# Attention stage: the first low weight half on GpSimd, norm values turned between projection halves, four slots for the split columns of w_o

**Profiler page.** The page is one execution under the profiler, slowest core; times in us unless marked ns, Lnnn a source line. Parts: engine busy times, 40 slices in busy tenths (PEclk is TensorE's granted clock), DMA queues, the critical chain, the costliest instruction groups (busy, mean ns, idle before and its releaser), DMA issues. The chain is left out here.

```text
span 1071.4 us, 18728 instructions
## 1 busy us (share of the span) xinstructions
PE 920.9 (86%) x7252; PEld 673.7 (63%) x7252; DVE 412.8 (39%) x952; ACT 285.3 (27%) x591; POOL 270.5 (25%) x423
## 2 busy tenths in 40 slices
PE   6999998985998889886599999769959998797885
PEld 5888877964555555553587878458835555454553
DVE  5256773346111111111668878653462111111114
ACT  5355653231211112110442111262322111111103
POOL 0900000013343334311043525220123442342110
PEclk8999998996999989999589999989969999999998
DMA  7512110676999999994825634315869999999956
GB/s 231 176 35 59 40 42 21 232 297 243 387 416 416 419 415 413 418 421 170 284 60 138 158 87 118 86 50 190 363 230 365 413 416 418 417 414 420 420 221 249
DMA packets 111699, 277.68 MB, mean 259 GB/s; under 512 B 34888, under 2 KB 73112, under 8 KB 86986
## 3 DMA queue, kind: packets, MB, share of 16 engines
q1 hardware_dynamic: 96054, 253.74, 62.1%
q0 software_dynamic: 11424, 17.87, 4.6%
q10 hardware_dynamic: 4132, 4.86, 1.9%
HBM read 266.25 MB, written 27.45 MB: 274 GB/s over the span
## 5 line engine op out<-in xcount | busy, mean ns | idle before, releaser
L1948 DVE COPY areaB<-ps 128x512 f32<-128x512 f32 x66 | 45.7, 692 | 362.2 <-PE ps L1931 362.2
L1914 PE MATMUL ps<-ring,areaB 128*64 128x256 f32 x640 | 157.1, 402 | 25.2 <-issue 23.5
L1915 PE MATMUL ps<-ring,areaB 128*64 128x256 f32 x640 | 157.5, 403 | 0.0
L1960 POOL DMA_INDIRECT pair_rows<-areaB,idx x66 | 67.6, 1024 | 266.8 <-DVE areaB L1948 259.3
L1914 PEld LDWEIGHTS ps<-ring,areaB 128*64 128x64 f32 x640 | 89.3, 145 | 69.7 <-issue 31.1
L1939 ACT ACTIVATE v_rows<-ps 128x256 f32<-128x256 f32 x66 | 25.3, 383 | 277.4 <-PE ps L1915 277.4
L1015 PE MATMUL ps<-conv_x_high,pw_halves 128*128 128x272 f32 x512 | 90.1, 297 | 0.3 <-DVE areaS L1219 0.3
L1915 PEld LDWEIGHTS ps<-ring,areaB 128*64 128x64 f32 x640 | 89.4, 145 | 0.0
L1955 POOL DMA_INDIRECT areaC<-h_rows,idx x66 | 68.7, 1040 | 55.8 <-issue 45.3
L1936 ACT ACTIVATE areaB<-ps 128x512 f32<-128x512 f32 x66 | 39.4, 597 | 149.1 <-PE ps L1906 149.1
L1931 PE MATMUL ps<-ring,areaB 128*64 128x512 f32 x320 | 76.1, 593 | 1.6 <-DVE areaB L1945 1.6
(11 more groups left out here) (351 smaller groups left out, 1812.7 us busy)
## 6 DMA issues: line engine op xcount, KB each, us to landing
ring<-in_w_gate SPq DMA_DIRECT2D x40, 1024.0 KB, 25.9
ring<-in_w_up SPq DMA_DIRECT2D x40, 1024.0 KB, 28.2
ring<-in_w_down SPq DMA_DIRECT2D x40, 1024.0 KB, 26.8
areaA<-in_w_gate SPq DMA_DIRECT2D x12, 1024.0 KB, 21.2
areaA<-in_w_up SPq DMA_DIRECT2D x12, 1024.0 KB, 24.1
wring<-in_w_down SPq DMA_DIRECT2D x12, 1024.0 KB, 21.0
h_T<-in_w_gate SPq DMA_DIRECT2D x12, 1024.0 KB, 22.6
h_T<-in_w_up SPq DMA_DIRECT2D x12, 1024.0 KB, 25.3
```

The lines of the kernel that those rows point to most:

```text
L1914: pe.matmul(ps[0:CAP, 2 + odd, 0:F], rows, ring_gate(ws)[:, k, :], start=(k == 0), stop=(k == KT - 1))
L1915: mm = pe.matmul(ps[CAP:P, 2 + odd, 0:F], rows, ring_up(ws)[:, k, :], start=(k == 0), stop=(k == KT - 1))
L1948: return v.tensor_copy(rows_out[:, s, :], ps[:, 5 + odd, :])
L1960: return gp.indirect_dma_start(pair_half_rows, bass.IndirectOffsetOnAxis(idx[:, RING + s:RING + 1 + s], 0), rows_out[:, s, :], None, bound ...
```

**Old kernel.**

| what | value |
|---|---|
| time, median of 3 runs | 1070.86 us (1070.24 to 1073.32) |
| span of the profiled execution | 1071.4 us |
| TensorE matmul busy | 920.9 us (86%) |
| VectorE busy | 412.8 us (39%) |
| ScalarE busy | 285.3 us (27%) |
| GpSimd busy | 270.5 us (25%) |
| HBM over the span | 274 GB/s |
| mean granted TensorE clock | 0.927 |

**Task.**

```python
def attend_probs(scores, dist, valid, sinks):
    slopes = alibi_slopes()[:, :, None, None]
    logits = scores * (HEAD_DIM ** -0.5) - slopes * dist.astype(jnp.float32)
    logits = jnp.where(valid, logits, NEG_INF)
    sink = sinks.astype(jnp.float32).reshape(N_KV_HEADS, GQA_GROUP)[:, :, None, None]
    return sink_softmax(logits, sink)
...
def attn_sample(h, cache_k, cache_v, w_qkv, w_o, sinks):
    b, t, _ = h.shape
    n_past = cache_k.shape[1]
    q, k, v = split_qkv(h, w_qkv)
    k_all = jnp.concatenate([cache_k.astype(k.dtype), k], axis=1)
    v_all = jnp.concatenate([cache_v.astype(v.dtype), v], axis=1)
    scores = jnp.einsum('bqkgd,bskd->bkgqs', q, k_all,
                        preferred_element_type=jnp.float32)
...
    p = attend_probs(scores, dist, valid, sinks)
    o = jnp.einsum('bkgqs,bskd->bqkgd', p.astype(v_all.dtype), v_all)
    o = o.reshape(b, t, N_HEADS * HEAD_DIM)
    y = jnp.einsum('bte,ed->btd', o, w_o)
...
def reference(...):
    for i in range(DEPTH):
        hp = rms_norm(xp, norm_mix_g[i])
        hs = rms_norm(xs, norm_mix_g[i])
        j = i // N_MIXERS
        if i % N_MIXERS == 0:
            yp, kp, vp = attn_prompt(hp, w_qkv[j], w_o[j], attn_sinks[j])
            ys, kn, vn = attn_sample(hs, cache_k[j], cache_v[j], w_qkv[j], w_o[j], attn_sinks[j])
...
        xp = xp + yp
        xs = xs + ys
        h_all = jnp.concatenate([rms_norm(xp, norm_ffn_g[i]).reshape(-1, D_MODEL),
                                 rms_norm(xs, norm_ffn_g[i]).reshape(-1, D_MODEL)], axis=0)
        m = hier_moe(h_all, w_group_router[i], b_group_router[i], w_expert_router[i],
                     b_expert_router[i], w_gate[i], w_up[i], w_down[i])
```

**Patch.** The low half of the first weight column (`w[:, 0, 1]`) is made on GpSimd instead of VectorE, with the order of ScalarE's and VectorE's work on the input rearranged around it, and three matmuls into an unused bank follow the turning of the inputs. The norm and bias values are turned between the two token halves of the second projection, and the value projections have banks of their own, two of them ahead of the spread of the norm factors. The split weights of w_o get two further slots, `w_back2` and `w_back3`, so that four columns are begun before the sample's output is there: their high and low halves are made by ScalarE and VectorE inside the sample's softmax. The banks of the sample's output and of w_o are laid out anew, and waits on `added` name the bank that is to be free.

```diff
+            v_bank = lambda t: ps[:, 2 + t // 2, (t % 2) * 256:(t % 2 + 1) * 256] if t < 4 else ps[0:NS, 7, 256:512]
             score_bank = lambda a, n: ps[:, 2 + a, (n % 2) * 256:(n % 2 + 1) * 256]
...
             Q0, O0, NW = 2, 10, 18
+            w_back_more = (halves("w_back2", [P, 2, KT, P], "C", 2304), halves("w_back3", [P, 2, KT, P], "B", 2048))
+            w_of = lambda i: w_back_more[(i - O0) % 4 - 2][:, :] if i >= O0 and (i - O0) % 4 >= 2 else w[:, i % 2]
+            back_bank = ((2, 4), (3, 5), (7, 0), (1, 2), (3, 4), (5, 7), (0, 1), (2, 3))
+            bank_free = {(3, 1): (0, 2), (4, 0): (1, 2), (4, 1): (0, 2), (5, 0): (1, 2), (5, 1): (0, 4), (6, 0): (0, 4), (6, 1): (1, 4),
+                         (7, 0): (1, 4), (7, 1): (0, 6)}
             w_back = w_o[0].rearrange("(m a i c) n -> m a c i n", m=2, a=2, i=G4)
...
-                    gp.wait_ge(v_ready, 1)
+                    gp.wait_ge(w_high[0], 1)
+                    gp.tensor_tensor(w[:, 0, 1], wring[:, 0], w[:, 0, 0].bitcast(F32), ALU.subtract).then_inc(w_ready[0], 1)
+                    gp.wait_ge(vals_turned, 1)
                     a = Steps(gp, tables)
...
                         mm.then_inc(x_turned, 1)
+                    for _ in range(3):
+                        pe.matmul(ps[:, 6, :], ident[:, :], x_in[:, 0, 0:512], start=True, stop=True)
...
                     def project(i, bank, ks, cs=(0, 1)):
-                        s = i % 2
                         for k in ks:
...
                                 for c in cs:
-                                    mm = pe.matmul(ps[:, bank + c, 0:TH], w[:, s, which, k, :], x[:, k, c * TH:(c + 1) * TH],
+                                    mm = pe.matmul(ps[:, bank + c, 0:TH], w_of(i)[:, which, k, :], x[:, k, c * TH:(c + 1) * TH],
                                                    start=(k == 0 and which == 0 and x is x_high), stop=(k == KT - 1 and which == 1))
...
                     project(0, 4, range(KT), (0,))
+                    pe.wait_ge(x_ready, NT)
+                    pe.wait_ge(x_kept, NT)
+                    project(0, 4, range(KT), (1,)).then_inc(projected[0], 1)
+                    pe.wait_ge(w_ready[1], 1)
+                    project(1, 0, range(KT), (0,))
                     pe.wait_ge(vals_landed, 7 * 16)
...
                     mm.then_inc(vals_turned, 1)
-                    pe.wait_ge(x_ready, NT)
-                    pe.wait_ge(x_kept, NT)
-                    project(0, 4, range(KT), (1,)).then_inc(projected[0], 1)
-                    pe.wait_ge(w_ready[1], 1)
-                    project(1, 0, range(KT)).then_inc(projected[1], 1)
-
+                    project(1, 0, range(KT), (1,)).then_inc(projected[1], 1)
+
+                    def values(t):
+                        for k in range(KT):
+                            if t < 4:
+                                for x, which in ((x_high, 0), (x_high, 1), (x_low, 0)):
+                                    mm = pe.matmul(v_bank(t), x[:, k, t * P:(t + 1) * P], v_halves[:, which, k, :],
+                                                   start=(k == 0 and x is x_high and which == 0), stop=(k == KT - 1 and x is x_low))
+                            else:
+                                mm = pe.matmul(v_bank(t), x_gained[:, 0, k, 0:NS], w_v[:, k, :],
+                                               start=(k == 0), stop=(k == KT - 1))
+                        mm.then_inc(v_projected, 1)
+
+                    pe.wait_ge(v_ready, 1)
+                    values(0)
+                    values(1)
                     pe.wait_ge(diag_ready, NT)
...
                     mm.then_inc(spread, 1)
-
-                    pe.wait_ge(v_ready, 1)
-                    for t in range(NT):
-                        if t >= 2:
-                            pe.wait_ge(v_kept, t - 1)
-                        for k in range(KT):
-                            if t < 4:
-                                for x, which in ((x_high, 0), (x_high, 1), (x_low, 0)):
-                                    mm = pe.matmul(ps[:, 2 + t % 2, 0:256], x[:, k, t * P:(t + 1) * P], v_halves[:, which, k, :],
-                                                   start=(k == 0 and x is x_high and which == 0), stop=(k == KT - 1 and x is x_low))
-                            else:
-                                mm = pe.matmul(ps[0:NS, 2, 0:256], x_gained[:, 0, k, 0:NS], w_v[:, k, :],
-                                               start=(k == 0), stop=(k == KT - 1))
-                        mm.then_inc(v_projected, 1)
+                    values(2)
+                    values(3)
+                    pe.wait_ge(rstd_kept, 2)
+                    values(4)
...
                     pe.wait_ge(cache_landed, 16)
-                    pe.wait_ge(rstd_kept, 2)
+                    pe.wait_ge(v_kept, NT)
                     for r in range(4):
...
                             pe.wait_ge(q_kept, j + 1)
-                        if j == 0 and hf == 0:
-                            pe.wait_ge(v_kept, NT)
                         after(pe, topped, 2 * j + hf)
...
                                 for g in range(HKV):
-                                    out = ps[32 * g:32 * g + 32, 7, b * DH:(b + 1) * DH]
+                                    out = ps[32 * g:32 * g + 32, 0, b * DH:(b + 1) * DH]
                                     rows = s_pn_T[:, b, 32 * g:32 * g + 32] if new else s_p_T[:, b, 32 * g:32 * g + 32]
...
                         for b in range(NB):
-                            mm = pe.transpose(ps[:, b // 4, (b % 4) * P:(b % 4 + 1) * P],
+                            mm = pe.transpose(ps[:, 4 + b // 4, (b % 4) * P:(b % 4 + 1) * P],
                                               o_twice[:, b].rearrange("p a d -> p (a d)"), ident[:, :])
...
                             turn(j - 1, 3)
-                            mix(j - 1, 2)
+                            if j < 7:
+                                mix(j - 1, 2)
                     OUT = ((0, o_high), (0, o_low), (1, o_high))
...
                             pe.wait_ge(w_ready[s], (O0 + n) // 2 + 1)
-                            after(pe, added[s], 2 * (n // 2))
+                        if ks[0] == 0 and (n, c) in bank_free:
+                            pe.wait_ge(added[bank_free[n, c][0]], bank_free[n, c][1])
                         for k in ks:
-                            if n < 2 and c == 0:
+                            if n < 4 and c == 0:
                                 pe.wait_ge(o_ready, k + 1)
                             for which, o in OUT:
-                                mm = pe.matmul(ps[:, 2 + n % 2 + 2 * c, 0:TH], w[:, s, which, k, :], o[:, k, c * TH:(c + 1) * TH],
+                                mm = pe.matmul(ps[:, back_bank[n][c], 0:TH], w_of(O0 + n)[:, which, k, :], o[:, k, c * TH:(c + 1) * TH],
                                                start=(k == 0 and which == 0 and o is o_high), stop=(k == KT - 1 and which == 1))
...
-                    mix(6, 3)
                     pe.wait_ge(topped, 16)
                     back(0, 0, range(0, 6))
+                    mix(6, 2)
+                    mix(6, 3)
                     back(1, 0, range(0, 6))
...
                     back(0, 0, (6,))
+                    back(1, 0, (6,))
                     mix(7, 0)
                     turn(7, 2)
-                    back(1, 0, (6,))
                     mix(7, 1)
                     turn(7, 3)
+                    pe.wait_ge(s_shifted, 1)
+                    back(2, 0, range(0, 7))
                     sample_turn()
...
                     mix(7, 3)
-                    back(0, 0, (7,))
                     sample_mix()
-                    back(1, 0, (7,))
+                    for n in range(3):
+                        back(n, 0, (7,))
+                    back(3, 0, range(0, 4))
                     sample_out_turn()
+                    back(3, 0, range(4, KT))
                     pe.wait_ge(s_o_ready, 1)
-                    for n in range(2):
+                    for n in range(KT):
+                        if n >= 4:
+                            back(n, 0)
                         back(n, 1).then_inc(projected[n % 2], 1)
-                    for n in range(2, KT):
-                        back(n, 0)
-                        back(n, 1).then_inc(projected[n % 2], 1)
-                        sums(n - 2, n == 2, False)
+                        if n >= 2:
+                            sums(n - 2, n == 2, False)
                     for k in (KT - 2, KT - 1):
...
                         act.wait_ge(w_landed[s], landed_by(i))
-                        after(act, projected[s], i // 2)
-                        nc.scalar.activation(w[:, s, 0], wring[:, s], ACT.Copy).then_inc(w_high[s], 1)
-
-                    take(0)
-                    for t in range(1, NT):
-                        take(t)
-                        x_highs(t - 1)
-                        if t == 2:
-                            high(0)
```

(88 more changed lines are left out.)

**Estimate beforehand.** It took TensorE, working almost without pause, to bound the attention stage, losing only waits and lower-clock stretches. Terms 1 + 1.5 + 0.5 + 5.5 + 2 - 0.5 = 10 us gave 1061 us, range 1056.5 to 1066.5.

**Effect.** Faster: a run takes 1.1% less time than it did.

The changed kernel took 1060.88 us (median of 4 runs, 1056.0 to 1064.57) against 1070.55 us: 9.7 us less, a ratio of 0.989 with a 95% interval of 0.9863 to 0.9917 (the two medians alone give 0.991). Its profiled execution has a span of 1054.2 us and took 1056.0 us, the shortest of the four times, so the span alone flatters the change. What the change does is read inside the attention stage.

What follows compares the result with a forecast made beforehand.

Steps and rivals of the forecast that it cites:

- filled waits: Around the sample softmax: w_o work drawn forward into TensorE's waits, together 6.1 us, shortens the stage by about 5.5 us.
- the extra copies: Ahead of the sample's softmax: ScalarE's and VectorE's added copies take back about 0.5 us of the gain.
- The clock at the sample: Around the sample's softmax: TensorE's clock, granted at 0.68, cost up to 3.2 us; 2 us counted as won.
- the two further w_o columns: Around the sample softmax: their 48 matmuls need no sample output and can be drawn forward into TensorE's waits, about 5.5 us.
- The way to a slower kernel: GpSimd over twice its estimate delays the start 3 us, extra copies lengthen the sample's chain: about 1074.5 us; slower 0.04.
- The start, 3 us: Start of attention: 1 us from GpSimd's low half, 1.5 from the clock, 0.5 from values ahead of the spread.
- one of its steps: Before the first projection: GpSimd makes the low half in 3.4 us, ending near 16.7 instead of 17.9; 1 us won.
- the wait ahead of the spread: Start of attention: value projections placed ahead of the spread of norm factors cover about 0.5 us.
- the three added matmuls: Start of attention: they fill TensorE's idle time so the clock is kept; up to 2.7 us back, 1.5 counted.
- an earlier end of attention shifts all behind it by as much: Expert stage: its buffers are full before it starts, so everything behind attention moves earlier by attention's whole gain.

**Why the prediction was right.**

The forecast was 1061 us (range 1056.5 to 1066.5) and 1060.88 us came. The main cause is the new order of TensorE's work between the loop over the pairs of heads and the end of w_o: with that order alone put back the kernel took 1068.55 us, 7.7 us more, and of the 8.9 us that the stretch from the first query projection to the last w_o matmul lost (173.1 to 164.2), 8.1 returned (172.3). That the forecast came within 0.1 us is luck: it counted 0.9 us too much at the start and 1.9 too little behind it, the median shows 9.7 of the 11.0 us that this makes at the end of w_o, and the runs of the changed kernel spread over 8.6 us.

- **That TensorE's waits around the sample's softmax can be filled, and that this shortens the stage: shown.** The forecast counted 5.5 us for filled waits, 2 for the clock and 0.5 back for the extra copies, together 7; 8.9 us came between the two marks. The waits of 2.5, 2.2, 1.4 and 0.8 us, together 7.0, became 0.2, 0.7 and a new pause of 0.8: 5.2 us less, near the 5.5. The rest is the clock.
- **The clock at the sample: right, and its term too small.** The forecast counted 2 us, for the stretch from 170 to 180 us, where the clock was granted at 0.68 before and at 1.00 after. In the 5 us from 175 TensorE began 21 matmuls at the lower of its two levels, 1.2 GHz, before and 43 at 2.4 GHz after: about half of that stretch, 2.5 us, was lost to the clock. The forecast left out the low stretch behind the wait of 2.5 us (granted at 0.83 from 150 to 160 us before, 1.00 after). In both together 36 w_o matmuls stood 0.227 us apart instead of 0.125, which makes about 3.7 us; with the 5.2 of the waits that is the 8.9. When the wait of 2.6 us ahead of the mixings came back by itself, the clock did not fall, so a wait of that length does not always cost it.
- **That the two further w_o columns are what fills the waits: half right.** Their 48 matmuls not drawn ahead cost 3.6 us between the marks, less than the 6 us that they last, because they also hold up the sample's chain, whose output came 3.6 us earlier without them. The first block of 18 matmuls, put behind the mixings again, cost 1.8 us. The forecast named neither this move nor the sample's mixing ahead of the last blocks of w_o. The two runs together explain 5.4 of the 8.1 us; how the other 2.7 divide between that mixing and what the moves do jointly was not taken apart.
- **The extra copies on ScalarE and VectorE before the softmax, 0.5 us: not seen.** With TensorE's order of before and those copies in place, the waits were the same 2.5, 2.2, 1.4 and 0.8 us as in the kernel before. The way to a slower kernel that the forecast named, to about 1074.5 us, hung on these copies and on a GpSimd operation of over twice the estimate, and neither came.
- **The start, 3 us: mis-sized, and one of its steps failed.** The step was that the first projection starts when GpSimd's low half is ready, 1 us earlier. GpSimd's operation ended at 16.48 us, near the 16.7 that were estimated, but the projection started only 0.26 us earlier: it also needs VectorE's subtraction for the third input tile, which took 3.30 us instead of 1.22 while GpSimd worked. With the low half made on VectorE again every subtraction took 1.22 us and the projection started 0.98 us earlier than with GpSimd: this part of the change costs time. That GpSimd's 3.16 us came near the 3.4 of the estimate is luck as well: its operation ended 2.20 us behind the VectorE subtraction that was under way when it began, in all six kernels that had it, so about 1 us of the 3.16 is a wait. The page "SBUF — State Buffer" of the Trainium skill, section "Who interferes with whom", says that a VectorE instruction with two SBUF inputs contends with a GpSimd instruction that reads SBUF, that the ports they share are an exclusive lock, and that the order of issue decides which of them blocks; the trace agrees, with a GpSimd operation that ends 2.20 us behind VectorE's earlier subtraction and a VectorE subtraction that ends 1.08 us behind GpSimd's operation. The start as a whole gave 2.1 us in the profile (query projection at 48.26 instead of 50.37), of which the clock makes some 1.4 (granted at 0.78 instead of 0.55 over the 6 us from 18), the wait ahead of the spread 0.4 (gone, with two value projections in its place) and the earlier first matmul 0.26. The forecast gave 1.5 us to the clock, for the three added matmuls. That they earn the 1.4 is not shown: without them the query projection started at 49.20, and with them at 47.59 to 49.51 in five kernels.
- **That an earlier end of attention shifts all behind it by as much: shown up to the expert stage.** The lead is 11.0 us at the last w_o matmul and 11.4 at the first turning of gathered rows (257.23 to 245.87). An earlier fetch of expert weights had no part in it that these runs can show: with the weights fetched at 191.9 instead of 184.1 us the median stayed at 1060.73 us. The median's 9.7 us is below the lead of 11.4 and the profiled span's 17.2 above it; the first expert stage alone varies by 5.8 us from profile to profile (below), enough for either.

**What to carry to other kernels.**

Where one engine bounds a stage, list its waits by what ends them and put work that needs nothing of theirs into each; then look whether that work holds up the chain that the next wait hangs on, for it is worth only what it does not delay. Count the lower clock behind each wait beside the wait itself: here it made some 3.7 of 8.9 us. More buffers for such work bring little by themselves: with the slots in place and the old order 0.8 us of the 8.9 were left. Before a small operation moves from VectorE to GpSimd, see what VectorE does with two SBUF inputs at that moment, since it can lose more there than the move frees: here the two took turns, and 2.2 us of GpSimd stood where 1.1 us of VectorE had stood.

**What the runs showed of the hardware.**

- A VectorE and a GpSimd subtraction of 128x1024 fp32, both with two inputs in SBUF, took turns. VectorE's took 1.22 us alone, and the one that was under way when GpSimd began kept its 1.22. GpSimd's, issued 0.3 to 0.4 us into it, lasted 2.99 to 3.17 us but in all six kernels ended 2.20 or 2.21 us behind it, whenever it had been issued. VectorE's next one lasted 3.25 to 3.30 us and ended 1.08 us behind GpSimd's. Nothing was done side by side, so the move to GpSimd replaced about 1.1 us by 2.2, which is the 1 us that it cost. In the kernel in which GpSimd was issued latest (13.56 instead of 13.32 us) it lasted 2.99 us instead of 3.16 and ended at 16.55, again 2.20 us behind VectorE's subtraction (13.13 to 14.35):

```profile
13.13 4.50 DVE L843 TENSOR_TENSOR mix_x_low<-ring,mix_x_high 128x1024 fp32r<-128x1024 f32 x2
...
13.56 2.99 POOL L401 TENSOR_TENSOR w_halves_A<-wring,w_halves_A 128x1024 fp32r<-128x1024 f32 x1 [11.25 <-ACT w_halves_A L716]
```

- The length of a wait does not decide alone whether TensorE's clock falls. Behind a wait of 2.50 us ahead of the last mixings it fell in the two kernels that had it (granted at 0.83 over 10 us), behind one of 2.59 us at the same place it stayed at 1.00, and behind one of 2.25 us ahead of the second half of w_o it fell to 0.73 over 5 us. At the start TensorE stood still for 2.7 to 2.8 us ahead of the first projection in five kernels, the changed one and four variants with the same start. In two (2.68 and 2.76 us) the clock stayed at 2.4 GHz (query projection at 47.59 and 47.78 us); in three (2.79, 2.82 and 2.84 us) it fell to 1.2 GHz for a stretch, at about 17.2, 16.8 and 19.1 us, the last of these 1.4 us after the projection had begun at the upper level (query projection at 48.26 to 49.51). That alone moves this mark by nearly 2 us. The page "TensorE: Matmul & The Clock Gate" of the Trainium skill, section "What's actually happening", says that the gate looks at activity in periods that run free of the kernel's start, so that the point of change varies; the five traces are in line with that, and no run shows the cause.
- The first expert stage, from the first turning of gathered rows to the first matmul of the convolution stage, took 270.2 to 276.0 us in the profiles of the eight kernels (275.2 before, 270.7 in the changed kernel), though the DMA engines moved 410 to 422 GB/s in most of it in all of them. It was 270.2 and 270.7 in the two that had the shortest spans, 1053.1 and 1054.2 us. The time of the fetch does not sort them: with the weights of the first two experts fetched late it took 275.2 and 275.8, with the earlier fetch 270.2 to 276.0. What sets it was not tried.
